# Filling TensorE's waits with products of constants in a chain of transformer blocks

**Profile.** One profiled execution on the slowest core, in us unless ns is written; L12 is line 12 of the kernel. 1 busy time (PEld: TensorE's weight loads), 2 busy tenths in 40 slices (PEclk: granted clock), 3 DMA queues, 4 the chain that ended last, 5 costly groups with the idle time before them and its releaser, 6 DMA issues. The chain is left out here.

```text
span 3363.7 us, 44305 instructions
## 1 busy us (share of the span) xinstructions
PE 3075.3 (91%) x18282; PEld 2539.3 (75%) x18282; DVE 2060.9 (61%) x3120; ACT 1437.1 (43%) x2249; POOL 0.2 (0%) x4
## 2 busy tenths in 40 slices
PE   6899987999997998999989699998889999988899
PEld 6799987788995666787874568787657787765799
DVE  5658757456855656767642577675556667646655
ACT  5446555255645434313242542233553323253544
POOL 0000000000000000000000000000000000000000
PEclk9899998999998998999999799999999999989899
DMA  6445553564553213555426145553103455231464
GB/s 202 126 151 163 175 176 112 170 187 127 172 166 112 64 46 99 163 175 166 166 78 147 47 134 172 159 172 97 51 11 109 163 173 165 94 99 38 131 185 155
DMA packets 231546, 445.51 MB, mean 132 GB/s; under 512 B 15697, under 2 KB 52817, under 8 KB 231345
## 3 DMA queue, kind: packets, MB, share of 16 engines
q1 hardware_dynamic: 228736, 438.23, 41.8%
q10 hardware_dynamic: 2608, 4.46, 0.4%
HBM read 432.21 MB, written 1.05 MB: 129 GB/s over the span
## 5 line engine op out<-in xcount | busy, mean ns | idle before, releaser
L1807 DVE TENSOR_TENSOR wlo_t<-raw_t,whi_t 128x1024 fp32r<-128x1024 f32 (+2 forms) x640 | 753.3, 1186 | 917.0 <-ACT whi_t L1155 916.2
L1155 ACT ACTIVATE whi_t<-raw_t 128x1024 fp32r<-128x1024 f32 (+2 forms) x640 | 652.4, 1027 | 1195.8 <-PE bank L712 1128.3
L710 PE MATMUL bank<-xn_hi,whi_t 128*128 128x256 f32 (+1 forms) x2720 | 925.9, 340 | 89.7 <-DVE xn_lo L2374 35.4
L711 PE MATMUL bank<-xn_lo,whi_t 128*128 128x256 f32 (+1 forms) x2720 | 911.0, 335 | 0.0
L712 PE MATMUL bank<-xn_hi,wlo_t 128*128 128x256 f32 (+1 forms) x2720 | 909.7, 334 | 0.0
L710 PEld LDWEIGHTS bank<-xn_hi,whi_t 128*128 128x128 f32 x2720 | 525.0, 193 | 177.3 <-issue 68.3
L711 PEld LDWEIGHTS bank<-xn_lo,whi_t 128*128 128x128 f32 x2720 | 525.8, 193 | 53.6 <-issue 2.2
L712 PEld LDWEIGHTS bank<-xn_hi,wlo_t 128*128 128x128 f32 x2720 | 525.0, 193 | 54.4
L710 PE MATMUL bank<-mlp_hi,whi_t 128*128 128x512 f32 (+1 forms) x1024 | 373.2, 364 | 0.0
L712 PE MATMUL bank<-mlp_hi,wlo_t 128*128 128x512 f32 (+1 forms) x1024 | 371.3, 363 | 0.0
L711 PE MATMUL bank<-mlp_lo,whi_t 128*128 128x512 f32 (+1 forms) x1024 | 371.3, 363 | 0.0
(11 more groups left out here) (413 smaller groups left out, 3978.8 us busy)
## 6 DMA issues: line engine op xcount, KB each, us to landing
bg_t<-in_w_mod SPq DMA_DIRECT2D x192, 512.0 KB, 4.0
raw_t<-in_w_mlp_in SPq DMA_DIRECT2D x128, 512.0 KB, 4.8
raw_t<-in_w_mlp_out SPq DMA_DIRECT2D x128, 512.0 KB, 4.8
raw_t<-in_ffn_w_up SPq DMA_DIRECT2D x80, 512.0 KB, 4.5
raw_t<-in_gla_w_in SPq DMA_DIRECT2D x48, 512.0 KB, 3.7
raw_t<-in_ffn_w_down SPq DMA_DIRECT2D x44, 512.0 KB, 4.7
raw_t<-in_xattn_wkv SPq DMA_DIRECT2D x32, 512.0 KB, 4.6
raw_t<-in_od_w_in SPq DMA_DIRECT2D x24, 512.0 KB, 4.2
```

Of the source, the lines that this page charges most:

```text
L710: nc.tensor.matmul(out, hi[:, kk - k0, col], x_hi, start=start, stop=False)
L711: nc.tensor.matmul(out, hi[:, kk - k0, col], x_lo, start=False, stop=False)
L1155: nc.scalar.activation(k.pair[s % NPAIR][0][:, 0:size], k.raw[s % NRAW][:, 0:size], ACT.Copy).then_inc(*k.w_hi.up(s))
L1807: nc.vector.tensor_tensor(lo, k.raw[s % NRAW][:, 0:size], hi.bitcast(F32), ALU.subtract).then_inc(*k.w_lo.up(s))
```

**Starting point.**

| what | value |
|---|---|
| time, median of 3 runs | 3365.23 us (3361.7 to 3369.22) |
| the profiled execution's own time | 3365.01 us |
| its span, first to last instruction | 3363.7 us |
| TensorE busy | 3075.3 us (91%) |
| VectorE busy | 2060.9 us (61%) |
| ScalarE busy | 1437.1 us (43%) |
| HBM read | 432.21 MB, 129 GB/s over the span |

**Task.**

```python
# first block, each of 2 layers
x = x + mixer(rmsnorm(x, norm_mix))             # layer 0: block attention + causal pooling; layer 1: spatial gating + gated delta rule
x = x + memory_cross_attention(rmsnorm(x, norm_xattn), mem_n, wq, wkv, wo)
x = x + conv_ffn(rmsnorm(x, norm_ffn), w_up, conv_w, w_down)
# then a final rmsnorm; second block, each of 4 layers (gla, conv, grouped attention, gla)
h = rms_norm(x, g_mix) * (1 + scale1) + shift1
x = x + gate1 * mixer(h)
h = rms_norm(x, g_mlp) * (1 + scale2) + shift2
x = x + gate2 * (relu(h @ w_mlp_in) ** 2 @ w_mlp_out)
```

**Change tried.** A function `warm(n)` takes a bank, makes n matmuls of 128 columns with the constants `ones` (stationary) and the first 128 columns of the constant tile (the identity), each overwriting the last, and gives the bank back unread. It waits for nothing but the bank. Calls of it are put into TensorE's order at norms (ahead of and behind the ones-sum) and at other places; nothing else changes.

```diff
+WARM = 128
+    def warm(n, among=None):
+        key = ("warm", warmed[0])
+        warmed[0] += 1
+        bank = take(key, among)
+        for _ in range(n):
+            nc.tensor.matmul(bank[:, 0:WARM], k.ones, k.con_t[:, 0:WARM])
+        k.banks.give(key)
-    def norm(tag, T):
+    def norm(tag, T, ahead=0, behind=0):
+        if ahead:
+            warm(ahead)
         ones_sum(tag, k.scr[2], T, k.norm_dve.at(("acc", tag, KD - 1)))
+        if behind:
+            warm(behind)
```

More of the change, by code:

```diff
@@ L608, in tensor_program @@
     mod = dict(step=0, done=[], turned=0)
+    warmed = [0]
     def take(key, among=None):
@@ L738, in ones_sum, with attention @@
             *k.ones_sum.up(tag))
-    def norm(tag, T):
+    def norm(tag, T, ahead=0, behind=0):
+        if ahead:
+            warm(ahead)
         ones_sum(tag, k.scr[2], T, k.norm_dve.at(("acc", tag, KD - 1)))
-    def attention(a, marks):
+        if behind:
+            warm(behind)
+    def attention(a, marks, ahead=0):
         tag, units = a.tag, a.units
@@ L757, in attention @@
                 u = units[j]
+                if j == 0 and ahead:
+                    warm(ahead)
                 banks = [take(("turn", tag, j, h)) for h in range(len(u.heads))]
@@ L787, in moba_layer @@
         product("ev_w_in", "p", k.xn, xn_of("mix0"), S)
-        attention(k.moba_attention(), [k.evac_act.at(("v", 0, 1))])
+        attention(k.moba_attention(), [k.evac_act.at(("v", 0, 1))], 12)
         fill(3, "pool")
         for g in range(4):
+            if g:
+                warm(6)
             bank = take(("pool", g))
@@ L803, in delta_layer @@
         fill(2, "sgu")
+        warm(32)
         pe.wait_ge(*k.mix_dve.at("sgu_w"))
@@ L817, in delta_layer @@
         product("od_w_in", "gate", k.xn, ready, S)
+        warm(35)
         for n in range(2):
@@ L908, in delta_layer @@
             ins.then_inc(*k.mix_pe.up(("o", n)))
+        warm(7)
         head_norm(2)
@@ L918, in memory_layer @@
         fill(1, ("x", layer))
+        warm(10)
         product("xattn_wq", ("qT", layer), k.xn, xn_of(("x", layer)), S)
@@ L925, in conv_ffn @@
         fill(2, ("ffn", layer))
-        norm(("f", layer), S)
+        norm(("f", layer), S, 8, 10)
         for c in range(0, FC, 4):
+            if c + 4 > FC:
+                warm(7)
             product("ffn_w_up", ("gate", layer, c), k.xn, xn_of(("f", layer)), S)
@@ L1011, in gla_layer @@
         product("gla_w_g1", ("low", g), k.xn, ready, T2, among=FIVE_BANKS)
+        warm(19, FIVE_BANKS)
         logits(0)
         product("gla_w_in", ("gq", g), k.xn, ready, TO, among=FIVE_BANKS, mid={0: lambda: logits(1)})
+        if last:
+            warm(33, FIVE_BANKS)
         product("gla_w_in", ("gk", g), k.xn, ready, T2, among=FIVE_BANKS)
@@ L1032, in gla_layer @@
         fill(2, ("gla", layer, "end"))
+        warm(28 if last else 34, FIVE_BANKS)
         product("gla_w_out", ("go", g), a["mixed"], lambda i: k.mix_dve.at(("mixed", g, i)), TO)
@@ L1063, in conv_layer @@
         fill(3, "mean")
-        norm("ln", T2)
+        norm("ln", T2, 42, 40)
         fill(3, "ln")
-        product("conv_w_pw2", "pw2", c["yh"], lambda i: k.mix_dve.at(("yh", i)), T2)
+        product("conv_w_pw2", "pw2", c["yh"], lambda i: k.mix_dve.at(("yh", i)), T2,
+                between={0: lambda: warm(18)})
     def grouped_layer(layer):
@@ L1089, in grouped_layer @@
                 among=FIVE_BANKS)
-        attention(k.grouped_attention(), [k.mix_dve.at(("rotated", 9)), k.evac_act.at(("av", 0, 3))])
+        attention(k.grouped_attention(), [k.mix_dve.at(("rotated", 9)), k.evac_act.at(("av", 0, 3))], 12)
         product("attn_w_out", "ao", a["oT"], attended("g", 32), T2)
@@ L1101, in tensor_program @@
     pe.wait_ge(*k.vec_in.at("vec"))
-    norm("mix0", S)
+    norm("mix0", S, 0, 12)
     for layer in range(2):
@@ L1111, in tensor_program @@
         if layer == 0:
-            norm("mix1", S)
+            norm("mix1", S, 5, 10)
     norm("final", S)
+    warm(36)
     for layer in range(LAYERS2):
@@ L1117, in tensor_program @@
         finish_modulation(layer, 3)
-        norm(("m", layer), T2)
+        norm(("m", layer), T2, 14 if layer else 0, 18 if layer else 0)
         fill(2, ("m", layer))
+        if not layer:
+            warm(8)
         if layer % 3 == 0:
@@ L1126, in tensor_program @@
         finish_modulation(layer, 6)
-        norm(("f2", layer), TO)
+        norm(("f2", layer), TO, 13 if layer else 6, 10 if last else 18)
         fill(2, ("f2", layer))
```

**Outcome.** New time over old: 0.9946, so faster.

The changed kernel took 3347.51 us (median of 4 runs, 3343.66 to 3351.89) against 3367.22 for the kernel before on the same chip (4 runs, 3361.7 to 3369.27): a ratio of 0.9946, 95% interval 0.9934 to 0.9958, or 18 us (14 to 22) faster; the two medians alone differ by 19.7. The forecast was 3354, 11 faster, in a range of 3343 to 3366. The run that was profiled took 3351.89 us; it was the slowest of the four.

The account below looks back on a forecast made before the run. It took TensorE's clock at 0.50 in work resumed after stops of 2 us and more as what could be won; gains 28.1 less costs 17.4, net 10.7 off 3365, gave 3354 us, range 3343 to 3366.

Parts of the forecast that it names:

- (g) to (j): Calls without enough wait at xattn_wq, gla_w_g1, conv_w_pw2, f2 of layer 0 and m of layer 3: 17.4 us cost.
- (h): gla_w_g1, both gla layers: 19 products come after the product, where only 0.69 us is waited: 7.1 us cost.
- (c): Four stages starting after a filled wait (ev_w_out, delta rule at L824, both gla_w_out): 9.7 us gained.
- (f): Last ffn_w_up pair, twice: 1.5 us each, half taken because VectorE releases the next stops: 1.5 us gained.
- (e): Spatial gating: 32 products start at the low clock and end 1.0 us late, work behind gains 3.1: net 2.1.
- The gains at norms: Restarts behind norms of 512 and 256 tokens and four ones-sums, 5.0 + 6.2 + 3.6: 14.8 us gained.
- (a): Five restarts behind norms of 512 tokens: 9.5 us gained, less 4.5 for stops at the second input tile: 5.0.
- rival 1: VectorE's third slab or the tiles before it bound all restarts behind norms, whose gains are lost: 3366; chance 0.18.
- (b): Four restarts behind norms of 256 tokens (both conv_ffn, mix1, last f2): 8.1 us less stops: 6.2 gained.
- rival 2: Products of constants don't hold the clock and overshoot the waits: 3422, or near 3375 in a milder form; chance 0.09.
- rival 3: The misplaced calls find unseen waits, or what they delay is waited for anyway: 3337; chance 0.11.
- rival 4: The clock is worth what the skill page's rule gives, half the throttled 283 us: 3241; chance 0.01.

Follow-up runs that it names:

- experiment 2: Only the misplaced calls kept, all calls that fill a wait left out, against the kernel before: 3382.45 us, ratio 1.0052.
- experiment 9: From experiment 6, only the products at stage ends kept, those at norms left out; against the kernel before: 3352.32 us, ratio 0.9961.
- experiment 8: From experiment 6, only the products at norms kept, calls elsewhere return at once; against the kernel before: 3344.8 us, ratio 0.9935.
- experiment 6: Changed kernel without misplaced calls, other products written into the bank taken longest ago without a turn; against the kernel before: 3328.21 us, ratio 0.9888.
- experiment 7: Experiment 6 plus products at long stops, as behind the second slab of gla_w_g1 and conv_w_pw2; against the kernel before: 3312.77 us, ratio 0.9842.
- experiment 11: From experiment 6, each count of products halved, rounded up; against the kernel before: 3351.52 us, ratio 0.9962.

**Why the prediction was right, and where it was short.**

**The price of a product, 0.223 us.** Right: 4.18 us for 18. Without this nothing else would have come out.

**The costs (g) to (j), 17.4.** Right, in size and in place: 17.5 by experiment 2 for 16.8 of them, and the places in the timeline match. In (h) the products start at the lower clock, because the stop just ahead of them had lost it, and hold TensorE for 4.73 instead of 4.24 us.

**The gains at stage ends, 13.3.** Right as a sum, 13.1 (8 to 18) by experiment 9, but that it came so close is partly luck, since the parts shift: by the jumps (c) gave 11.6 and (f) 2.5, more than forecast, and (e) 1.4, less. Pooling's six products did keep the clock for ev_w_out (2.2), the part that was called least sure.

**The gains at norms, 14.8.** Too small: 21.9 by experiment 8, and 14.8 is outside its interval. Two steps were off. One is the zero for the start of the kernel ("a stretch held by the weights' supply: 0"), where 1.9 us came. The other is the stop for the second tile in (a). The prediction takes 0.45 of a whole stretch as saved and then 0.9 us off, but the first three matmuls neither gain nor lose, since the second input tile sets the start of the fourth in both kernels. TensorE's timeline before:

```profile
1701.07 0.77 PE L710 MATMUL bank<-xn_hi,whi_t 128*128 128x512 f32 x1 [4.82 <-DVE xn_lo L2374]
...
1702.56 0.79 PE L710 MATMUL bank<-xn_hi,whi_t 128*128 128x512 f32 x1
```

These starts are 1.49 us apart, and so are those at 1692.72 and 1694.21 after the change. Behind them 9 of the 12 matmuls are left, which take 9 x 0.234 = 2.1 at full rate: 5.28 - 1.49 - 2.1 = 1.7, which is this place's jump, where the prediction's way gives 5.28 x 0.45 - 0.9 = 1.5. The other four are 0.2 larger each as well. The jumps at norms give 16.6, with the start 18.5, inside the interval. The trace of experiment 8, a run 16.6 us shorter than the profiled one of the kernel before, has much the same jumps (those of (a): 0.8, 1.8, 0.8, 1.8, 1.1). What lies between 18.5 and 21.9 differs from run to run, or is measurement; no row shows it.

**The net.** The forecast was 11, the result 18. Measured apart, gains and costs make 37.7 - 17.5 = 20, which agrees with 18 within the intervals. The costs being right, all of the error lies in the gains, 28.1 against 37.7, and of that the jumps name some 6 us (norms 1.8, the start 1.9, stage ends 2.2); the rest has no rows, and the size of single terms stays open by that much.

**The rivals.** VectorE as the new bound (rival 1): no; the restart has stops of 0.80 and 0.55 us and then none (PE 5.30 of 5.30 from 1698.00 on), and (a) and (b) came in full. Products of constants that don't hold the clock (rival 2): no; 1.00 under them, on ones and an identity, and even as transposes. Misplaced calls that cost nothing (rival 3): no, by experiment 2. The rule of rival 4: no. The Trainium skill, page "TensorE: Matmul & The Clock Gate", section "Terms", takes the penalty as the throttled time times (1 - K/N), here by half. By it 183 us less of that time would make the kernel an estimated 91 us shorter. This case doesn't agree: the gains were 38 (experiment 6), a fifth of the 183. What could be won was in the resumed work, as the earlier trace rows said. In experiment 7 it is 53 us for 283 - 60 = 223, a quarter.

**What to carry to other kernels.**

Where TensorE waits for a chain of other engines and then resumes under a lower clock, cheap products with constants in the wait are worth about 0.45 of the resumed work that ran at the lower level (here 38 us for some 81, the 74 of the prediction and twice 3.4 for (f)); sum that work stretch by stretch, not the throttled time. Put each call at the instruction that has the wait in its brackets, which may be the middle of a product (the third slab), because at any other place its whole length is a cost: taking the misplaced calls out gave some 19 us (3347.5 to 3328.2), and calls at the stops that they had missed, with a few more, another 15 (to 3312.8). Give such work no turn in a rotation of buffers, since adding or taking out one turn moves every later one, and leave the end of the wait free: three quarters of the right count cost 5 us, five quarters 9.

**What the hardware showed that was not expected.**

Stops of nearly the same length did different things: 2.03 us lost the clock around a ones-sum (experiment 11), 2.10 kept it at gla_w_out, 2.34 kept it in the last gla layer of the changed kernel, and 1.94 behind a late weight transfer lost it in the delta rule. Rows of the changed kernel's timeline:

```profile
570.46 1.13 PE L844 MATMUL bank<-con_t,spread_a 128*128 128x128 f32 x8 [0.73 <-DVE spread_a L2197]
...
580.04 0.64 PE L643 MATMUL bank<-bg_t,silu_c 128*32 128x256 f32 x8 [1.94 <-DMA bg_t<-in_w_mod]
580.61 1.77 PE L844 MATMUL bank<-con_t,spread_a 128*128 128x128 f32 x8
...
2968.73 0.47 PE L721 MATMUL bank<-xn_hi,whi_t 128*128 128x512 f32 x1 [2.34 <-ACT gla_q L1236]
```

The eight records at 580.61 take 1.77 us, where they take 1.13 at 570.46; and the matmuls directly behind the stop (0.64) had still run at full rate. So the border between 1.87 and 2.00 us that the prediction read from the earlier trace rows is not a sharp one. The kernel before shows it too: the last of those rows ends at a stop of 1.60 us like many inside it, and the clock falls 1.07 us behind that one (columns as in the earlier trace rows):

```profile
2501.66:2505.07 3.41, 3.41 (x20) 0.50 0.00 0
```

The border held well enough here because the filled waits leave 0.3 to 0.9 us, far below it.

A stop isn't even needed. Two stretches of the changed kernel and a row of its timeline, at spatial gating (columns as in the earlier trace rows):

```profile
478.00:485.40 7.40, 7.40 (x46) 6.44 (x45) 3.20 (x7) 5.90 (x10) 0.00 (x0) 1.00 0.37 95
485.40:495.64 10.24, 10.24 (x56) 8.64 (x56) 7.03 (x13) 7.03 (x15) 0.00 (x0) 0.50 0.92 286
...
485.41 0.35 PE L715 MATMUL bank<-whi_t,xn_hi 128*128 128x8 f32 x1
```

TensorE has no idle time there, and from 482.81 on it makes split matmuls of 8 columns one behind the other; under these the clock falls. The kernel before does the same from 488.18 on, and its clock is at 0.50 from 491.21. That is what (e) met as a clock that is down before the wait; the 32 products come behind it. What about this work lets the clock fall was not tested.

Runs of one kernel also spread (3343.66 to 3351.89 for the changed kernel), while experiment 7, where most long stops are filled, spread over 3311.95 to 3314.26 only. That fewer chances for the clock to fall make a kernel steadier would explain it; it was not tested.
